# Keys and values in plain fp32 instead of three split products, with a weight ring of eleven slots

## The chip, the cores and the metric

The kernel runs on all 8 NeuronCores of one Trainium2 chip. Every core runs the same program on its own 32 of the 256 tokens; the cores do not exchange data. The metric is the device time of the slowest core in microseconds (us). Each core has five engines that are named here as the profile names them: PE (TensorE), DVE (VectorE), ACT (ScalarE), POOL (GpSimd) and SP (SyncE, which here only issues transfers), and 16 DMA engines.

## The reference

One transformer layer, all in fp32, for x of 256 tokens by 2048 and a memory of 256 tokens by 2048:

```
h = x @ w_in                                  # queries, keys, values of three attentions, gates, merge gates
o_a = differential attention                  # 8 heads, keys k_diff, values
o_b = compressed + selected + window attention  # 16 heads in 4 groups, keys k_nsa, values
o_m = attention over the memory               # 4 heads; keys and values from mem @ w_mem_kv
y = sum over 3 branches( sigmoid(merge) * (branch @ w_branch) ) @ w_out
x = layer_norm(ALPHA * x + y)
x = layer_norm(ALPHA * x + peer_ffn(x))
```

`peer_ffn` scores each token against 128 + 128 keys for each of 8 heads, picks 16 experts for each head, gathers a row of 2048 numbers of `peer_u` for every pick, takes the dot product with x, and mixes the rows of `peer_v` of the same picks.

The products with the keys' and values' weights are the only ones that every core needs for all 256 tokens. All others are for its own 32.

## The kernel before

**Weights.** All weight matrices are cut into 176 pieces of 128 x 2048 fp32 (1 MB), in the order in which they are used (`STREAM`, lines 82 to 91). SP copies them in that order into a ring of `RING` = 8 slots (line 355). Piece n goes to slot n % RING, and from the ninth on SP first waits until piece n - RING has been multiplied (semaphore `s_used`). The order is: 12 rounds of three light pieces and one key piece; 8 rounds of one heavy piece (4 keys, 4 values) and three or four light ones; 8 groups of two `merge2` pieces, with a value piece ahead of every other group; six groups of `cmp`, `wv_mem` and `up_mem` pieces, with a value piece ahead of the first, third, fourth and fifth; then the rest of `up_*`, `w_out`, and `wq0`, `wq1`.

**Light pieces.** PE multiplies a light piece for the core's 32 tokens: four matmuls of a 128 x 32 stationary and a 128 x 512 moving tile, each into its own 32 partitions (`bands`, line 619), as plain fp32. In the trace one fp32 matmul is two records.

**Heavy pieces.** The 16 key pieces and 12 value pieces (`HEAVY`) are multiplied with all 256 tokens. Both factors are split into a high half (rounded to the type fp32r, which ScalarE's copy does) and a low half (the difference). For x this is done once (ACT copies into `x_hi`, DVE subtracts into `x_lo`). For each weight piece it is done in two halves: ACT copies 128 x 1024 numbers into `w_hi` (`high`, line 400), POOL subtracts (`low_ring`, line 372), and PE multiplies hi*hi, hi*lo and lo*hi (`heavy`, lines 657 and 660). A key piece has 16 chunks of a 128 x 128 stationary and 256 moving columns, thus 48 matmuls; a value piece has 4 chunks times 2 token tiles with 512 moving columns, thus 24 matmuls. `w_hi` is one buffer of the size of a slot; ACT may overwrite it only when PE has used its half.

**Order on ACT.** The calls `high(n)` stand in ACT's program among its other work, and every engine works in the order of its program. One of them matters below: `high(25)` stands ahead of the gelu of the compressed attention's hidden rows (lines 523 and on), and PE needs these rows for the transposes of line 821, which stand between `wv_mem` pieces 1 and 2.

**The expert stage.** After the second half of `wq` pieces has begun, PE scores the first of two heads, DVE picks 16 experts (ends on line 1225), and POOL issues an indirect DMA (line 386) of 1 MB for each pick. 32 picks of `u_tab` and 32 of `v_tab` go through `NEST` slots: 5 spare ones (free from the start) and the 8 of the ring (each free when its last weight piece has been multiplied), 13 in all; later ones wait until the dot product (DVE, line 1241) or the mixing (PE, line 984) has used a slot.

Of the kernel before, what the change touches and what calls it, by code (L numbers as in the profile page):

```python
# [25 lines left out]
F32R = mybir.dt.float32r  # L26
# [33 lines left out]
RING = 8  # L60
# [36 lines left out]
O_XH = O_XT + 4096  # L97
O_WH = O_XH + 4096
O_M1 = O_WH + HW
# [25 lines left out]
def build(nc, x_t, packed, x_own, mem_t, stream, gate_lam, onehot_tab, keys_t, ln_params, band_id, u_tab, v_tab, out):  # L125
    ctx = ExitStack()
    with ctx:
# [5 lines left out]
        def place(name, dt, first, end):  # L133
# [4 lines left out]
        split_parts = [place("low_ring", F32R, O_RING, O_XT), place("split_x", F32R, O_XT, O_WH),  # L138
                       place("high_weights", F32R, O_WH, O_M1)]

        def cut(pieces, off, n, height):
            first, _, tensor = next(x for x in pieces if x[0] <= off and off + n <= x[1])
            return tensor[0:height, off - first:off - first + n]
# [4 lines left out]
        def at(off, n, height=P):  # L148
            return cut(parts, off, n, height)

        def at_r(off, n):
            return cut(split_parts, off, n, P)
# [3 lines left out]
        x_hi, x_lo = at_r(O_XH, DC * T), at_r(O_XT, DC * T)  # L156
        ring_lo = [at_r(O_RING + s * HW, HW) for s in range(RING)]
        w_hi = at_r(O_WH, HW)
# [111 lines left out]
        assert work[0] <= O_XT + 3 * HW  # L270
        spare = [at(O_M1, HW), at(O_M1 + HW, HW), at(O_R, HW), at(O_XT + 3 * HW, HW), at(O_WH, HW)]
# [10 lines left out]
        s_gath = [sem(f"experts_landed_{s}") for s in range(RING + 5)]  # L282
        s_used = sem("slots_multiplied")
        s_hi, s_split, s_half = sem("weights_high_ready"), sem("weight_halves_split"), sem("first_halves_multiplied")
        s_xt = [sem(f"x_t_landed_{q}") for q in range(2)]
        s_xhi, s_xlo = sem("x_high_ready"), sem("x_low_ready")
# [54 lines left out]
        def used_by(name, i):  # L341

            return SLOT[name, i] + 1
# [17 lines left out]
        def _(pool):  # L361
# [28 lines left out]
        def _(act):  # L390
# [15 lines left out]
            def high(n):  # L406

                slot = SLOT[HEAVY[n]] % RING
                act.wait_ge(s_ring[slot], 16 * (SLOT[HEAVY[n]] // RING + 1))
                for h in range(2):  # L410
                    part = slice(h * (HW // 2), (h + 1) * (HW // 2))

                    if n and h == 0:
                        act.wait_ge(s_half, n)
                    elif n:
                        act.wait_ge(s_used, used_by(*HEAVY[n - 1]))
                    copy(w_hi[:, part], ring[slot][:, part]).then_inc(s_hi, 1)

# [5 lines left out]
            for q in range(4):  # L424
                part = slice(q * 1024, (q + 1) * 1024)
                act.wait_ge(s_xt[q // 2], 16)
                copy(x_hi[:, part], xt[:, part]).then_inc(s_xhi, 1)
            high(0)
            for n in range(3):
                high(n + 1)  # L430
                key_copy(n)
# [10 lines left out]
            high(4)  # L442
# [8 lines left out]
            high(5)  # L451
# [3 lines left out]
            for n in range(5, 11):  # L455
                high(n + 1)
                key_copy(n)
            act.wait_ge(s_used, used_by("q", DC - 1))
            copy(q_sb, ps[:, 1, :], scale=A_DQK ** -0.5).then_inc(s_q, 1)
            for n in range(11, 14):  # L460
                high(n + 1)
                key_copy(n)
# [17 lines left out]
            for n in range(14, 16):  # L480
                high(n + 1)
                key_copy(n)
            merge_gate(0, 0)
            high(17)
            high(18)
            act.wait_ge(s_mmx, 1)
            act.activation(e_mem, ps[:, 4, 0:T], ACT.Exp, bias=mem_nmx, accum_out=mem_sum).then_inc(s_mexp, 1)
            high(19)
# [19 lines left out]
            high(20)  # L508
# [3 lines left out]
            high(21)  # L512
            high(22)
            high(23)
            value_copy(1)
            high(24)
            merge_gate(2, 0)
            high(25)
# [19 lines left out]
            high(26)  # L538
# [7 lines left out]
            high(27)  # L546
# [61 lines left out]
        def _(pe):  # L608
# [17 lines left out]
            def keys_of_all(name, i, bank):  # L626
                w = landed(name, i).rearrange("p (c n) -> p c n", c=DC)
                for c in range(DC):
                    last = pe.matmul(ps[:, bank, 0:T], w[:, c, :], xt[:, c, :], start=c == 0, stop=c == DC - 1)
                last.then_inc(s_used, 1)  # L630

# [5 lines left out]
            def heavy(name, i):  # L637

                at_n = HEAVY.index((name, i))
                slot = SLOT[name, i] % RING  # L640
# [8 lines left out]
                hi, lo = (w.rearrange("p (c n) -> p c n", c=chunks) for w in (w_hi, ring_lo[slot]))  # L649
                for h in range(2):  # L650
                    pe.wait_ge(s_split, 2 * at_n + h + 1)
                    for c in range(h * chunks // 2, (h + 1) * chunks // 2):
                        for w, x in ((hi, xh), (hi, xl), (lo, xh)):
                            first, final = w is hi and x is xh, w is lo
# [13 lines left out]
            for n in range(12):  # L668
# [37 lines left out]
                if n == 0:  # L706
                    pe.wait_ge(s_xlo, 4)
# [649 lines left out]
```

## Time and profile before

| | |
|---|---|
| time, median of 3 runs | 789.98 us (789.46 to 791.2) |
| the profiled execution | 788.92 us; span of its slowest core 787.1 us (core 7), of the others 782.8 to 786.8 us |
| PE, DVE, ACT, POOL busy | 489.8, 153.8, 113.7, 221.7 us |
| moved by DMA, one core | 259.99 MB, mean 330 GB/s |

The span is the time from a core's first to its last instruction. Busy time is that of the engine's own work; a busy PE is not one at its peak, as matmuls overlap.

### The profile page before, as it was taken

Reading aid. Unit: us, or ns where it says so; the run is one execution under the profiler, and the core shown is the slowest. Engines: PE = TensorE matmul, PEld = TensorE weight load, DVE = VectorE, ACT = ScalarE, POOL = GpSimd, SP = SyncE. Lnnn points to the kernel's source line nnn. Section 1 sums busy time; section 2 is a strip of 40 time slices with the busy share of each in tenths; the row PEclk is TensorE's granted clock in tenths of the full one; section 3 lists DMA queues with packets and bytes.
Section 4 is the critical chain, followed back from the end, with each engine's and each line's share of the span. In section 5 each row is a group of like instructions: output and inputs, shape, how many; then the busy total and the mean of one; then the engine's idle time right before and its main releaser. Section 6 shows DMA issues by size and latency. Waiting matters only on the chain.

```text
span 787.1 us, 7481 instructions; the slowest of 8 cores (782.8 to 787.1 us)
## 1 busy us (share of the span) xinstructions
PE 489.8 (62%) x3279; PEld 258.0 (33%) x3279; DVE 153.8 (20%) x273; ACT 113.7 (14%) x186; POOL 221.7 (28%) x127
## 2 busy tenths in 40 slices
PE   0398759888969958977499578556640000166555
PEld 0177547667745634535265011002210000000000
DVE  1100000100001081100212000001249987500001
ACT  2113121213131132111333000001010000000000
POOL 0124243426242224222240000000065883322200
PEclk9998988999989988988799556556655555555555
DMA  8999999999999999999989999999999999999994
GB/s 266 341 341 341 321 327 341 336 341 342 330 345 337 343 331 341 337 341 336 332 276 343 339 347 344 324 344 345 341 318 334 345 343 341 336 337 341 341 328 177
DMA packets 36673, 259.99 MB, mean 330 GB/s; under 512 B 4063, under 2 KB 4892, under 8 KB 5404
## 3 DMA queue, kind: packets, MB, share of 16 engines
q1 hardware_dynamic: 25920, 187.57, 70.3%
q0 software_dynamic: 9216, 67.11, 25.0%
q10 hardware_dynamic: 1504, 4.82, 2.0%
q8 instruction: 26, 0.43, 0.2%
q14 instruction: 7, 0.06, 0.0%
HBM read 259.20 MB, written 0.29 MB: 330 GB/s over the span
## 4 chain that ended last, share of the span: by engine, by line
DMA 66%; PE 21%; POOL 6%; ACT 2%; DVE 2%; issue 1%; SPq 0%; POOLq 0%; ACTq 0%
DMA raw_ring<-in_stream 48%; DMA raw_ring<-in_v_tab,work 14%; PE ps L660 8%; PE ps L657 6%; DMA raw_ring<-in_u_tab,work 4%; POOL low_ring L372 4%; PE ps L619 3%; ACT high_weights L400 2%; POOL raw_ring L386 2%; PE ps L827 1%; PE ps L739 1%; POOL main L386 1%; PE ps L984 1%; DVE main L1241 1%; POOL work L386 1%
## 5 line engine op out<-in xcount | busy, mean ns | idle before, releaser
L372 POOL TENSOR_TENSOR low_ring<-raw_ring,high_weights 128x1024 fp32r<-128x1024 f32 x56 | 131.4, 2365 | 281.6 <-ACT high_weights L400 281.5
L619 PE MATMUL ps<-raw_ring,main 128*32 128x512 f32 x832 | 129.0, 725 | 39.3 <-DMA raw_ring<-in_stream 38.1
L660 PE MATMUL ps<-split_x,high_weights 128*128 128x256 f32 x512 | 110.1, 316 | 33.4 <-POOL low_ring L372 33.1
L984 PE MATMUL ps<-raw_ring,main 128*32 128x512 f32 x176 | 41.6, 1037 | 122.8 <-DVE main L1245 99.1
L660 PEld LDWEIGHTS ps<-split_x,high_weights 128*128 128x128 f32 x512 | 93.3, 223 | 47.1 <-issue 45.4
L400 ACT ACTIVATE high_weights<-raw_ring 128x1024 fp32r<-128x1024 f32 x56 | 56.4, 1051 | 270.5 <-DMA raw_ring<-in_stream 261.8
L660 PE MATMUL ps<-split_x,low_ring 128*128 128x256 f32 x256 | 79.7, 311 | 0.0
L657 PE MATMUL ps<-high_weights,split_x 128*128 128x512 f32 x192 | 60.6, 442 | 28.0 <-POOL low_ring L372 28.0
L386 POOL DMA_INDIRECT main<-in_u_tab,work x9 | 16.8, 1870 | 169.7 <-DVE work L1225 160.7
L619 PEld LDWEIGHTS ps<-raw_ring,main 128*32 128x32 f32 x832 | 21.6, 118 | 116.4 <-DMA raw_ring<-in_stream 81.7
L660 PEld LDWEIGHTS ps<-split_x,low_ring 128*128 128x128 f32 x256 | 57.0, 222 | 0.0
L984 PEld LDWEIGHTS ps<-raw_ring,main 128*32 128x32 f32 x176 | 4.4, 139 | 158.6 <-DVE main L1245 99.5
L657 PEld LDWEIGHTS ps<-high_weights,split_x 128*128 128x128 f32 x192 | 40.4, 216 | 42.7 <-issue 19.1
L400 ACT ACTIVATE main<-ps 128x256 f32<-128x256 f32 (+4 forms) x64 | 24.9, 420 | 120.1 <-PE ps L634 36.4
L1241 DVE CUSTOM_DVE_ANT_0 main<-raw_ring,main 128x2048 f32<-128x2048 f32 x17 | 39.0, 2292 | 7.6 <-DMA raw_ring<-in_u_tab,work 6.4
L386 POOL DMA_INDIRECT raw_ring<-in_v_tab,work x22 | 25.2, 1146 | 39.9 <-PE ps L984 28.4
L968 PE MATMUL ps<-raw_ring,main 128*32 128x256 f32 x256 | 24.6, 534 | 13.7 <-DMA raw_ring<-in_stream 13.7
L657 PE MATMUL ps<-low_ring,split_x 128*128 128x512 f32 x96 | 32.8, 426 | 0.0
L1167 DVE SCALAR_TENSOR_TENSOR main<-main,ps 128x512 f32<-128x512 f32 x2 | 1.4, 688 | 145.8 <-PE ps L984 96.6
L386 POOL DMA_INDIRECT raw_ring<-in_u_tab,work x17 | 27.6, 1622 | 4.6 <-issue 4.3
L676 PE MATMUL ps<-raw_ring,main 128*32 128x256 f32 x128 | 9.7, 444 | 25.9 <-DMA raw_ring<-in_stream 25.9
L582 ACT ACTIVATE main<-main 128x512 f32<-128x512 f32 x2 | 1.4, 724 | 147.1 <-DVE main L1170 147.1
(176 smaller groups left out, 360.8 us busy)
## 6 DMA issues: line engine op xcount, KB each, us to landing
raw_ring<-in_stream SPq DMA_DIRECT2D x176, 1024.0 KB, 19.8
work<-in_x_t SPq DMA_DIRECT2D x2, 1024.0 KB, 13.3
main<-in_mem_t ACTq DMA_DIRECT2D x1, 2048.0 KB, 18.8
main<-in_keys_t ACTq DMA_DIRECT2D x1, 1024.0 KB
main<-bias_rows ACTq DMA_DIRECT2D x4, 192.0 KB, 19.6
main<-in_packed SPq DMA_DIRECT2D x1, 631.0 KB, 19.9
main<-in_gate_lam ACTq DMA_DIRECT2D x1, 512.0 KB, 9.6
raw_ring<-in_v_tab,work POOLq DMA_INDIRECT x22, 38.0
```

Of the source, the lines that this page charges most:

```text
L372: pool.tensor_tensor(ring_lo[slot][:, part], ring[slot][:, part], w_hi[:, part].bitcast(F32), ALU.subtract).then_inc(s_split, 1)
L386: pool.indirect_dma_start(nest[m % NEST], None, table, bass.IndirectOffsetOnAxis(ap=pick_u[:, m % PICKS:m % PICKS + 1], axis=0)).then_inc( ...
L400: return act.activation(dst, src, ACT.Copy, **kw)
L619: last = pe.matmul(ps[ROWS * j:ROWS * (j + 1), bank, :], rows_t, w[:, BAND * j:BAND * (j + 1)], start=first, stop=final)
L657: last = pe.matmul(ps[:, 2 + t, :], x[:, 4 * (i % 4) + c, t * P:(t + 1) * P], w[:, c, :], start=first and i % 4 + c == 0, stop=final and i ...
L660: last = pe.matmul(ps[:, 2 + at_n % 2, 0:T], w[:, c, :], x[:, c, :], start=first and c == 0, stop=final and c == DC - 1)
L676: last = pe.matmul(ps[ROWS * j:ROWS * (j + 1), 4, 0:M_DH], xq[:, 2 * i + c, :], w[:, c, M_DH * j:M_DH * (j + 1)], start=i + c == 0, stop=i ...
L739: last = pe.matmul(ps[:, 4, 0:T], r_t[:, c, :], memt[:, c, :], start=c == 0, stop=c == DC - 1)
L827: last = pe.matmul(ps[ROWS * m:ROWS * (m + 1), 1, 0:M_DH], r_t[:, 2 * k + c, ROWS * m:ROWS * (m + 1)], w[:, c, M_DH * m:M_DH * (m + 1)], s ...
L968: last = pe.matmul(ps[ROWS * j:ROWS * (j + 1), 1 + h, 0:T], rows_of[:, c % 4, c // 4, :], w[:, k, T * j:T * (j + 1)], start=c == 0, stop=c ...
L984: last = pe.matmul(ps[ROWS * j:ROWS * (j + 1), 0, :], spread[:, m, :], nest[g % NEST][:, BAND * j:BAND * (j + 1)], start=m == 0, stop=m == ...
L1241: dve.tensor_tensor_reduce(dot_out, nest[m % NEST], x_rep, 1.0, 0.0, ALU.mult, ALU.add, hidden[:, m:m + 1]).then_inc(s_dot, 1)
```

## The change

Keys and values are multiplied as plain fp32: one matmul for each chunk (16 for a key piece, 8 for a value piece) straight from the ring and from `xt`. PE waits for the landing of the piece itself. The calls of `high`, POOL's subtractions, the split of x on ACT and DVE, their semaphores and buffers (`x_hi`, `w_hi`) go. The ring has 11 slots. The scratch tiles of the expert stage move down in the `work` part, two of the five spare slots of the gathers go (so `NEST` is 3 + 11 = 14), and `ln_in` is now in the place of spare slot 2 (`O_R`), which it leaves before the gathers.

```diff
-RING = 8
+RING = 11
...
-        work = [O_XT + HW + P]
-        ln_in = at(O_XT, HW, BANDS).rearrange("p (k n) -> p k n", k=4)
-        band_sb = at(O_XT + HW, P, BANDS)
+        work = [O_XT + P]
+        ln_in = at(O_R, HW, BANDS).rearrange("p (k n) -> p k n", k=4)
+        band_sb = at(O_XT, P, BANDS)
...
-        spare = [at(O_M1, HW), at(O_M1 + HW, HW), at(O_R, HW), at(O_XT + 3 * HW, HW), at(O_WH, HW)]
+        spare = [at(O_M1, HW), at(O_M1 + HW, HW), at(O_R, HW)]
...
-            for n, (name, i) in enumerate(HEAVY):
-                slot = SLOT[name, i] % RING
-                for h in range(2):
-                    part = slice(h * (HW // 2), (h + 1) * (HW // 2))
-                    pool.wait_ge(s_hi, 2 * n + h + 1)
-                    pool.tensor_tensor(ring_lo[slot][:, part], ring[slot][:, part], w_hi[:, part].bitcast(F32),
-                                       ALU.subtract).then_inc(s_split, 1)
...
-            high(25)
...
-                hi, lo = (w.rearrange("p (c n) -> p c n", c=chunks) for w in (w_hi, ring_lo[slot]))
-                for h in range(2):
-                    pe.wait_ge(s_split, 2 * at_n + h + 1)
-                    for c in range(h * chunks // 2, (h + 1) * chunks // 2):
-                        for w, x in ((hi, xh), (hi, xl), (lo, xh)):
...
+                w = landed(name, i).rearrange("p (c n) -> p c n", c=chunks)
+                for c in range(chunks):
+                    if name == "v":
+                        for t in range(TT):
+                            last = pe.matmul(ps[:, 2 + t, :], x_of[:, 4 * (i % 4) + c, t * P:(t + 1) * P], w[:, c, :],
+                                             start=i % 4 + c == 0, stop=i % 4 == 3 and c == 3)
+                    else:
+                        last = pe.matmul(ps[:, 2 + at_n % 2, 0:T], w[:, c, :], x_of[:, c, :], start=c == 0,
+                                         stop=c == DC - 1)
+                last.then_inc(s_used, 1)
...
                 if n == 0:
-                    pe.wait_ge(s_xlo, 4)
+                    pe.wait_ge(s_xt[0], 16)
+                    pe.wait_ge(s_xt[1], 16)
```

## Rows read from the trace of the kernel before

**Rows 1.** The page: DMA share and rate in 40 slices.

```profile
DMA  8999999999999999999989999999999999999994
GB/s 266 341 341 341 321 327 341 336 341 342 330 345 337 343 331 341 337 341 336 332 276 343 339 347 344 324 344 345 341 318 334 345 343 341 336 337 341 341 328 177
```

**Rows 2.** The page: the chain that ended last, by engine.

```profile
DMA 66%; PE 21%; POOL 6%; ACT 2%; DVE 2%; issue 1%; SPq 0%; POOLq 0%; ACTq 0%
```

**Rows 3.** Windows of core 7; "x" counts instructions; last columns TensorE clock, DMA share, rate.

```profile
120.00:360.00 240.00, 198.25 (x1284) 134.37 (x1283) 33.25 (x66) 51.06 (x72) 82.78 (x36) 0.91 1.00 339
420.00:560.00 140.00, 92.33 (x546) 23.39 (x548) 6.86 (x15) 13.17 (x29) 0.00 (x0) 0.62 1.00 342
...
396.00:400.00 4.00, 4.00 (x31) 2.87 (x33) 0.00 (x0) 0.59 (x1) 0.00 (x0) 1.00 0.72 289
400.00:404.00 4.00, 3.96 (x65) 2.54 (x57) 0.49 (x3) 1.80 (x3) 3.46 (x2) 1.00 0.72 238
404.00:408.00 4.00, 4.00 (x20) 3.27 (x18) 2.48 (x8) 0.53 (x2) 1.26 (x1) 1.00 0.93 244
408.00:412.00 4.00, 4.00 (x30) 1.88 (x28) 0.00 (x0) 2.06 (x2) 2.53 (x2) 1.00 0.99 287
412.00:416.00 4.00, 4.00 (x20) 3.20 (x18) 2.45 (x6) 1.10 (x4) 2.19 (x1) 1.00 1.00 313
```

**Rows 4.** The same windows of core 0, which stood at 786.8 us.

```profile
400.00:404.00 4.00, 4.00 (x68) 2.24 (x66) 0.00 (x0) 1.82 (x2) 3.07 (x2) 1.00 0.51 141
```

**Rows 5.** The same window of core 1.

```profile
400.00:404.00 4.00, 3.96 (x34) 3.00 (x26) 2.31 (x9) 0.91 (x3) 2.57 (x2) 1.00 1.00 414
```

**Rows 6.** SP's transfers of weights around the gap: start us, us, what.

```profile
392.08 0.33 SPq L355 DMA_DIRECT2D raw_ring<-in_stream  x1
...
399.25 0.33 SPq L355 DMA_DIRECT2D raw_ring<-in_stream  x1
```

**Rows 7.** Timeline of ACT and PE; in brackets idle time before and its releaser.

```profile
383.84 2.01 ACT L400 ACTIVATE high_weights<-raw_ring 128x1024 fp32r<-128x1024 f32 x2 [25.41 <-DMA raw_ring<-in_stream]
...
387.16 0.77 ACT L523 ACTIVATE main<-ps 60x256 f32<-60x256 f32 x2
...
387.98 0.47 PE L821 MATMUL ps<-main 60*128 60x60 f32 x4 [10.18 <-ACT main L523]
```

**Rows 8.** Pieces of the chain, in order of time: start us, us, what.

```profile
58.85 1.07 ACT high_weights L400
...
62.47 8.46 PE ps L660 x48
...
129.75 5.96 PE ps L660 x48
...
258.97 7.11 PE ps L739 x32
266.07 5.47 PE ps L657 x24
```

**Rows 9.** PE by line and shape: busy us, mean ns of one.

```profile
L773 PE MATMUL ps<-main 128*128 128x512 f32 x16 | 7.1, 599 | 0.0
```

**Rows 10.** One light piece at either clock, from the chain.

```profile
125.59 1.00 PE ps L619 x8
...
481.40 1.98 PE ps L619 x8
```

**Rows 11.** Windows of core 7 in which PE works without a pause.

```profile
300.00:320.00 20.00, 20.00 (x90) 11.33 (x89) 2.77 (x4) 2.39 (x3) 4.66 (x2) 1.00 1.00 342
```

**Rows 12.** The first gather, and windows of core 7 around it.

```profile
574.84 1.09 POOL L386 DMA_INDIRECT main<-in_u_tab,work  x1 [160.65 <-DVE work L1225]
...
574.00:577.00 3.00, 1.93 (x16) 0.59 (x16) 0.49 (x3) 0.00 (x0) 1.89 (x2) 0.50 0.80 333
577.00:580.00 3.00, 1.93 (x16) 0.59 (x16) 0.00 (x0) 0.00 (x0) 2.19 (x4) 0.50 0.78 262
```

**Rows 13.** The chain's last transfer.

```profile
740.55 37.74 DMA raw_ring<-in_v_tab,work
```

More of the change, by code:

```diff
@@ L137, in build @@
         parts = [place("raw_ring", F32, O_RING, O_XT), place("work", F32, O_XT, O_M1), place("main", F32, O_M1, SB)]
[L138 to L143, printed above, removed]
         ps = ctx.enter_context(nc.psum_tensor("ps", [P, 8, 512], F32))
@@ L148, in at @@
         def at(off, n, height=P):
-            return cut(parts, off, n, height)
-        def at_r(off, n):
-            return cut(split_parts, off, n, P)
+            first, _, tensor = next(x for x in parts if x[0] <= off and off + n <= x[1])
+            return tensor[0:height, off - first:off - first + n]
         ring = [at(O_RING + s * HW, HW) for s in range(RING)]
         xt = at(O_XT, DC * T)
-        x_hi, x_lo = at_r(O_XH, DC * T), at_r(O_XT, DC * T)
-        ring_lo = [at_r(O_RING + s * HW, HW) for s in range(RING)]
-        w_hi = at_r(O_WH, HW)
         memt = at(O_M1, DC * T).rearrange("p (c t) -> p c t", c=DC)
@@ L281, in build @@
         s_ring = [sem(f"weights_landed_{s}") for s in range(RING)]
-        s_gath = [sem(f"experts_landed_{s}") for s in range(RING + 5)]
+        s_gath = [sem(f"experts_landed_{s}") for s in range(RING + 3)]
         s_used = sem("slots_multiplied")
-        s_hi, s_split, s_half = sem("weights_high_ready"), sem("weight_halves_split"), sem("first_halves_multiplied")
         s_xt = [sem(f"x_t_landed_{q}") for q in range(2)]
-        s_xhi, s_xlo = sem("x_high_ready"), sem("x_low_ready")
         s_pack, s_gatelam, s_table, s_mem, s_late = (sem(n) for n in (
@@ L404, in _ @@
             act.dma_start(memt, mem_t).then_inc(s_mem, 16)
-            def high(n):
-                slot = SLOT[HEAVY[n]] % RING
-                act.wait_ge(s_ring[slot], 16 * (SLOT[HEAVY[n]] // RING + 1))
-                for h in range(2):
[L411 to L417, printed above, removed]
             def key_copy(n):
@@ L422, in key_copy @@
                 copy(dst[:, i, :], ps[:, 2 + n % 2, 0:T]).then_inc(s_kev, 1)
[L424 to L428, printed above, removed]
             for n in range(3):
-                high(n + 1)
                 key_copy(n)
@@ L624, in own @@
                 bands(name, i, bank, xq[:, i, :], i == 0, i == DC - 1)
[L626 to L630, printed above, removed]
             def transposes(bank, src, done):
@@ L648, in heavy @@
                 chunks = 4 if name == "v" else DC
-                hi, lo = (w.rearrange("p (c n) -> p c n", c=chunks) for w in (w_hi, ring_lo[slot]))
-                for h in range(2):
-                    pe.wait_ge(s_split, 2 * at_n + h + 1)
-                    for c in range(h * chunks // 2, (h + 1) * chunks // 2):
-                        for w, x in ((hi, xh), (hi, xl), (lo, xh)):
-                            first, final = w is hi and x is xh, w is lo
-                            if name == "v":
-                                for t in range(TT):
-                                    last = pe.matmul(ps[:, 2 + t, :], x[:, 4 * (i % 4) + c, t * P:(t + 1) * P], w[:, c, :],
-                                                     start=first and i % 4 + c == 0, stop=final and i % 4 == 3 and c == 3)
-                            else:
-                                last = pe.matmul(ps[:, 2 + at_n % 2, 0:T], w[:, c, :], x[:, c, :],
-                                                 start=first and c == 0, stop=final and c == DC - 1)
-                    last.then_inc(s_used if h else s_half, 1)
-            xh, xl = (x.rearrange("p (c t) -> p c t", c=DC) for x in (x_hi, x_lo))
+                w = landed(name, i).rearrange("p (c n) -> p c n", c=chunks)
[8 more added lines that the diff above has]
+                last.then_inc(s_used, 1)
+            x_of = xt.rearrange("p (c t) -> p c t", c=DC)
             pe.wait_ge(s_pack, 16)
@@ L997, in link @@
                 dve.wait_ge(s_v, chain[0])
-            for q in range(4):
-                part = slice(q * 1024, (q + 1) * 1024)
-                dve.wait_ge(s_xhi, q + 1)
-                dve.tensor_tensor(x_lo[:, part], xt[:, part], x_hi[:, part].bitcast(F32),
-                                  ALU.subtract).then_inc(s_xlo, 1)
             dve.wait_ge(s_pack, 16)
```

22 lines of the change are left out of this document (1 added, 21 removed).

## The prediction

> **What bounds the kernel now.** I read the page's DMA lines first, then its chain of waits, then windows of several cores, then the timeline where the windows show a gap.
>
> The DMA lines have a 9 in 37 of 40 slices, and most slices read 336 to 345 GB/s [rows 1]. The chain that ended last is DMA for 66% [rows 2]. Two long windows with quite different work beside the transfers have the same rate: 339 GB/s while keys and values are multiplied, 342 with light pieces only, both at share 1.00 [rows 3]. So the core is bound by its transfers from about 4 us to 778 us (740.55 + 37.74, the last landing [rows 13]). It ends 9 us later, at 787.1, after the last expert and the norm, and the change touches neither. An edit on PE, ACT or POOL then moves the end only if it closes a gap in the transfers or opens one. The reader is to look in the last two columns of the windows for a share below 1.
>
> There are two such gaps. The large one is at 396 to 416 us of core 7: shares 0.72, 0.72, 0.93, 0.99, 1.00 and rates 289, 238, 244, 287, 313 [rows 3]. SP issued a piece at 392.08 and the next at 399.25, so for 7.2 us nothing was added to the queue [rows 6]. SP was waiting for used slots, and PE had used none because it stood still for 10.18 us until 387.98, waiting for ACT's gelu (line 523). ACT had been idle for 25.41 us in `high(25)`, whose weights landed only at 383.84 [rows 7]. A wait for one piece thus stopped PE on work that had nothing to do with it. The small gap is at 574 to 580 us, shares 0.80 and 0.78: the weight pieces run out just before the first gathers, issued from 574.84 on, begin to move [rows 12].
>
> **The price of the gap.** Taken by rate, against 341: (52 + 103 + 97 + 54 + 28) GB/s x 4 us = 1336 KB, or 3.9 us. Taken by share: (0.28 + 0.28 + 0.07 + 0.01) x 4 = 2.6 us. Core 0 has nearly the same span (786.8). Its gap is shorter, and its main window of 4 us runs at share 0.51 and 141 GB/s [rows 4], which is 2.0 us by share and 2.3 us by rate. If each core gets back its own gap, core 7 comes to 783.2 to 784.5 and core 0 to 784.5 to 784.8. The slowest core would then be core 0. I take the lower end for it, 784.5, a gain of 2.6 us over 787.1.
>
> One more row bears on this. In the window in which core 0 moves 141 GB/s, core 1 moves 414 at share 1.00 [rows 5]: what one core leaves, its neighbour takes. If only the pair's sum counts, the two cores together lost 682 - 555 = 127 GB/s in that window (682 is twice 341), which is 0.7 us. That is the first rival.
>
> The Trainium skill says the same of the memory (HBM Reference, Specifications): two cores share the bandwidth of their domain, and one alone measures well above its share. By that rule the trace agrees as to the sharing, and the gain would be that of the rival, some 1 us, in place of 2.6.
>
> **What goes.** (a) The stall of ACT in `high(25)`: the gelu starts when the `cmp` pieces are used, needs its 0.77 us and a table load, and PE has two `wv_mem` pieces to do meanwhile. The 10.18 us fall to nearly 0. No work is queued behind a new wait: the only waits added are those of PE for the landing of the heavy pieces and of x, which its old wait for POOL had inside it. (b) The split ahead of each heavy piece: from ACT's copy at 58.85 to the first matmul at 62.47 are 3.6 us [rows 8], 28 times. That is hidden behind the ring's slots already and earns nothing by itself, since the transfers run at 1.00 beside it [rows 3]. (c) The work of splitting x on ACT and DVE: hidden, 0.
>
> **What comes.** A key piece becomes 16 fp32 matmuls with 256 columns. The trace has exactly such work in line 739: 16 matmuls (32 records), 7.11 us, full clock [rows 8]. A value piece becomes 8 fp32 matmuls with 512 columns, as in line 773: 7.1 us [rows 9]. They replace 5.96 us (8.46 where the clock was low) and 5.47 us. So PE has 1.1 us more for a key piece and 1.6 us more for a value piece: 16 x 1.1 + 12 x 1.6 = 37 us of work more, and 28 x 3.6 us of waits less.
>
> Is there room? A piece takes 1.049 MB / 341 GB/s = 3.07 us to arrive. The first 12 rounds are 48 pieces, 147 us; PE needs 12 x 7.1 + 36 light ones at 1.0 [rows 10] + 7 of transposes and gate logits = 128. From there to the last value piece there are 77 pieces, 237 us; PE needs 16 x 7.1 = 114, 61 light ones of 0.9 to 1.8 at about 62 in all, and an estimated 35 for the rest, of which the two memory products of lines 739 and 773 are 14.2 and transposes and scores 21: 211. So at full clock PE is busy for 339 of 384 us, 0.88. It stays off the path, and the waits ahead of a key piece shrink to about 12.3 - 10.1 = 2.2 us a round.
>
> (d) The ring: 11 slots hold 33.8 us of transfers in place of 24.6. Even a stall of 10 us as the one above would now leave 9 us more in the queue. So the gap has two causes and the change takes both away; either alone would most likely do.
>
> (e) The gathers: 3 spare slots in place of 5, but 14 in all in place of 13. The first pick needs the scores that PE computes behind `wq1` 1. So by then the 3 spare slots and those of `wq0` 5 to 7 and `wq1` 0 and 1 are free, 8 in place of 5 + 2 = 7. Cost 0. The small gap at 574 to 580 stays: it is set by the distance from landing of `wq1` 1 to the pick, which goes through PE, ACT and DVE work that isn't changed. It costs (0.20 + 0.22) x 3 = 1.3 us; were it closed too, the gain would be 3.9.
>
> (f) `ln_in` in another place, fewer instructions: 0.
>
> Sum: 788.92 - 2.6 = 786.3 for an execution like the profiled one. Its time lies 1.06 us below the median of the runs, so the same gain from the median gives 787.4. Bounds of the likeliest case: gain 1.5 (one gap by share, another core becoming the slowest) to 5 (3.9 and most of the small gap), so 785 to 788.5.
>
> **Rivals.**
>
> 1. *The gap was shared away.* The gain is 0.7 to 1 us as worked out above, or another core with no gap of its own was at the limit anyway. For it: the cores span 782.8 to 786.8, and a neighbour moved 414 GB/s. Against it: the two slowest cores both show the gap, the fastest ones hardly. Time 789.1, no change. Chance 0.2.
>
> 2. *PE becomes the bound (slower).* The place is the stretch from the first key piece to the last value piece. The 339 us of full-clock work fit into 384 us only if the granted clock stays high. With the ring's cushion (10 slots of 3.07 = 31 us beside the one in work) the mechanism decides below a mean clock of 339 / 415 = 0.82. At 0.78 PE needs 435 us, 20 more than there is with the cushion, and the time is 790 + 20 - 2.6, about 807. For it: after a pause of at least 3.6 us PE took 8.46 us for a key piece in place of 5.96 [rows 8]. Light pieces alone run at 1.98 us, half clock, in the later stretch [rows 10]. Against it: with no pause the clock is 1.00 for 20 us at a time [rows 11], the mean over 120 to 360 us is 0.91 with all its pauses [rows 3], the pauses get shorter, and a PE that falls behind has none, so its clock comes back. Chance 0.12.
>
> 3. *Both gaps close.* The deeper queue also smooths the stretch at 574 to 580 and slices such as 318 and 324 [rows 1]. Gain 5, time 785. Chance 0.13.
>
> The forecast itself has 0.55.
>
> **How the numbers follow.** What differs by less than 0.2% (1.6 us) can't be told from no change here, so faster means below 788.4. Faster: 0.13 of rival 3 and 0.5 of the forecast, 0.64 with a small part of rival 1. Same: 0.05 of the forecast and most of rival 1, 0.23. Slower: rival 2 and a little for a mild form of it, 0.13. The range is 784.5 to 791.5: it holds the forecast, rivals 1 and 3, and a mild rival 2, and leaves out its full form.
>
> **What would show it.** In the windows of the changed kernel, 396 to 416 us at share 1.00 and about 340 GB/s on all cores, and no PE wait of line 821's transposes beyond 1 us. Key and value pieces at 7.1 us each. PE clock of at least 0.88 over 120 to 360. A share of about 0.8 still there for some 5 us before the first gathers. The last landing at about 775. The prediction is wrong if a window before 420 us has a share under 0.95, if PE is busy without a pause there, or if the rate outside the gaps isn't that of before.

## The result and the profile after

The changed kernel takes 793.0 us in the median of 10 runs (790.47 to 794.33), the kernel before 789.12 us on the same chip (10 runs, 788.28 to 791.2). The ratio is 1.0038, with an interval of 1.0026 to 1.0051. It is slower, by more than the 0.2% that can be told from no change. The forecast was 787.4 and faster, so its sign and its range are both wrong. The profiled execution took 793.15 us. Its slowest core is core 3 with a span of 791.3 us, 4.2 us more than the 787.1 of core 7 on which [rows 1 to 3] rest; the others have 785.0 to 790.8.

The page of the changed kernel, core 3: DMA share and rate in 40 slices, the chain by engine, and the issue line of the weights, whose last number is the median time from issue to landing.

```profile
DMA  8999999999999999999999999999959999999995
GB/s 260 344 337 341 321 331 340 341 332 340 339 343 335 340 334 336 346 331 340 341 336 339 337 338 343 344 323 342 325 184 319 345 343 344 330 336 340 341 336 222
...
DMA 68%; PE 21%; POOL 6%; DVE 2%; issue 2%; another core or an unknown queue 1%; ACT 0%; SPq 0%; POOLq 0%
...
raw_ring<-in_stream SPq DMA_DIRECT2D x176, 1024.0 KB, 31.2
```

The dip of before (276 in the 21st slice, [rows 1]) is gone: 336 stands there. A deeper one has come up in the 30th slice, 184 GB/s, where before had 318. That is at about 573 to 593 us, where the weights end and the gathers begin. The windows of core 3 show both places; the last three columns are the TensorE clock, the DMA share and the rate.

```profile
120.00:360.00 240.00, 218.39 (x1063) 116.97 (x1062) 30.50 (x66) 17.46 (x37) 0.00 (x0) 0.95 1.00 338
...
396.00:400.00 4.00, 2.10 (x38) 0.86 (x31) 0.00 (x0) 0.00 (x0) 0.00 (x0) 1.00 0.95 332
400.00:404.00 4.00, 2.62 (x12) 1.62 (x13) 1.89 (x10) 0.91 (x3) 0.00 (x0) 0.54 0.99 324
404.00:408.00 4.00, 4.00 (x7) 1.50 (x6) 0.00 (x0) 0.00 (x0) 0.00 (x0) 0.61 1.02 352
...
568.00:572.00 4.00, 3.44 (x42) 1.67 (x44) 0.37 (x2) 0.77 (x2) 0.00 (x0) 0.63 0.84 320
572.00:576.00 4.00, 2.31 (x28) 0.63 (x20) 3.79 (x22) 0.00 (x0) 0.00 (x0) 0.80 0.36 154
576.00:580.00 4.00, 3.00 (x28) 1.19 (x32) 3.76 (x10) 0.00 (x0) 0.00 (x0) 0.50 0.15 63
580.00:584.00 4.00, 2.93 (x30) 0.73 (x24) 0.40 (x3) 0.00 (x0) 2.71 (x3) 0.50 0.21 47
584.00:588.00 4.00, 2.49 (x18) 0.75 (x17) 0.00 (x0) 0.68 (x2) 3.06 (x4) 0.50 0.94 326
```

Against 0.72 at 396 to 404 us in [rows 3] the share is 0.95 and 0.99. Against 0.80 and 0.78 for 6 us in [rows 12] it is 0.36, 0.15 and 0.21 for 12 us. The same windows of the same core, in the kernel before:

```profile
572.00:576.00 4.00, 2.66 (x24) 0.99 (x28) 0.58 (x3) 0.00 (x0) 2.52 (x3) 0.50 0.49 164
576.00:580.00 4.00, 3.15 (x28) 0.79 (x20) 0.00 (x0) 0.00 (x0) 3.19 (x4) 0.50 1.00 344
580.00:584.00 4.00, 0.69 (x2) 0.29 (x2) 0.00 (x0) 0.48 (x2) 2.92 (x5) 0.50 0.99 307
```

Up to the end of the weights the stages run as forecast. Timeline of core 3 after the change, with the idle time ahead and its releaser in brackets:

```profile
373.91 0.77 ACT L464 ACTIVATE main<-ps 60x256 f32<-60x256 f32 x2 [15.96 <-PE ps L738]
378.27 0.33 PE L750 MATMUL ps<-main 60*128 60x60 f32 x4
...
576.47 1.93 PE L897 MATMUL ps<-raw_ring,main 128*32 128x256 f32 x16 [0.77 <-DMA raw_ring<-in_stream]
...
580.29 0.17 DVE L1147 CAST work<-work 128x16 uint32<-128x16 f32 x1
580.75 1.08 POOL L360 DMA_INDIRECT main<-in_u_tab,work  x1 [579.52 <-DVE work L1147]
...
581.41 1.94 PE L897 MATMUL ps<-raw_ring,main 128*32 128x256 f32 x16 [0.54 <-DMA raw_ring<-in_stream]
583.87 1.94 PE L897 MATMUL ps<-raw_ring,main 128*32 128x256 f32 x16 [0.53 <-DMA raw_ring<-in_stream]
```

The gelu (now line 464) runs at 373.91 instead of 387.16, waits for PE and not behind a split, and the transposes (now line 750) come at once, with no 10.18 us ahead of them [rows 7]. The last `wq` pieces are multiplied one by one as they land, until 585.8 us, though from 572 us on few engines were still busy. And the first gather is issued at 580.75, 5.9 us later than in [rows 12]. So the last landing is at 744.31 + 39.28 = 783.59 us by the last transfer of the chain, against 778.29 [rows 13].

### What holds the end of the weights

The share says that engines are idle there, the timeline says that pieces still come in. Both are true, since a transfer is not one thing. Each piece raises its semaphore 16 times, once for each of its 16 shares, and the trace records every one. The piece counts as landed at the sixteenth. Computed from these records, in us from the start of the core's span:

| piece | after, core 3: first share | thirteenth | last | before, core 7: first | thirteenth | last |
|---|---|---|---|---|---|---|
| 20 | 84.6 | 86.4 | 89.8 | 84.6 | 86.1 | 88.3 |
| 100 | 334.1 | 339.9 | 345.2 | 335.8 | 339.3 | 343.0 |
| 140 | 461.3 | 470.3 | 477.1 | 468.9 | 469.7 | 471.8 |
| 175 (the last) | 570.2 | 576.6 | 583.8 | 576.0 | 577.3 | 580.0 |

After the change the first share of the last piece is there 5.8 us earlier than before, and its last share 3.8 us later. Most engines are ahead of where they were; the piece waits for the ones that are behind. Their lag, last share less first, I call the spread. Its median over the 8 cores, by pieces:

| kernel | 10-30 | 60-90 | 90-120 | 120-150 | 150-170 | 170-176 |
|---|---|---|---|---|---|---|
| before | 3.2 | 5.4 | 6.8 | 4.3 | 4.9 | 5.5 |
| after | 3.4 | 6.7 | 8.9 | 12.6 | 14.6 | 14.4 |

In the kernel before the spread also grows up to piece 120, and then it falls, just at the gap of 396 to 416 us. My reading of this: while the queue is empty, the engines that are ahead stop and the late ones draw level. The gap that I wanted closed would then be where the kernel before paid for the spread, and the changed kernel pays at the end of the weights. The experiments test it. The first picks need `wq1` 1, piece 169, whose last share lands at 568.4 us after the change (core 3) and at 562.4 before (core 7).

The Trainium skill has the two facts under this (DMA: Bandwidth & Descriptors, Why a DMA increments its semaphore by 16 and not by 1): the engines of one transfer finish independently, each adds 1 when its own data is there, and "only the full 16 means 'all data landed'". The trace agrees: on core 3 there are 16 events for each piece, up to 19.8 us apart (piece 130; 16.8 for piece 170).

### The profile page after: what moved, and what is told of

Its sections match the earlier page's. It is cut to its first block, busy times and chain, and to the rows that moved or that the text cites. A ratio compares the mean times of both kernels' runs of the same rounds, so it can differ in the third digit from the quotient of the medians.

```text
span 791.3 us, 6628 instructions; the slowest of 8 cores (785.0 to 791.3 us)
## 1 busy us (share of the span) xinstructions
PE 521.9 (66%) x2927; PEld 231.1 (29%) x2927; DVE 144.5 (18%) x269; ACT 55.8 (7%) x126; POOL 99.9 (13%) x71
## 4 chain that ended last, share of the span: by engine, by line
DMA 68%; PE 21%; POOL 6%; DVE 2%; issue 2%; another core or an unknown queue 1%; ACT 0%; SPq 0%; POOLq 0%
DMA raw_ring<-in_stream 54%; DMA raw_ring<-in_v_tab,work 15%; PE ps L588 8%; PE ps L585 4%; POOL raw_ring L360 4%; PE ps L558 3%; POOL main L360 2%; PE ps L702 1%; PE ps L738 1%; PE ps L913 1%; PE ps L604 0%; PE ps L897 0%; PE ps L650 0%; PE ps L631 0%
## 5 line engine op out<-in xcount | busy, mean ns | idle before, releaser
L588 PE MATMUL ps<-work,raw_ring 128*128 128x256 f32 x512 | 127.0, 411 | 19.2 <-DMA raw_ring<-in_stream 19.2
L588 PEld LDWEIGHTS ps<-work,raw_ring 128*128 128x128 f32 x512 | 105.0, 208 | 48.7 <-issue 30.1
L585 PE MATMUL ps<-raw_ring,work 128*128 128x512 f32 x192 | 93.8, 646 | 8.3 <-DMA raw_ring<-in_stream 8.3
L360 POOL DMA_INDIRECT main<-in_u_tab,work x9 | 16.8, 1867 | 593.7 <-DVE work L1147 579.5
L585 PEld LDWEIGHTS ps<-raw_ring,work 128*128 128x128 f32 x192 | 38.8, 206 | 60.1 <-issue 55.3
L1163 DVE CUSTOM_DVE_ANT_0 main<-raw_ring,main 128x2048 f32<-128x2048 f32 x23 | 52.7, 2292 | 4.6 <-DMA raw_ring<-in_u_tab,work 1.4
L360 POOL DMA_INDIRECT raw_ring<-in_v_tab,work x26 | 36.7, 1412 | 36.6 <-PE ps L913 32.0
L360 POOL DMA_INDIRECT raw_ring<-in_u_tab,work x23 | 36.4, 1583 | 6.2 <-issue 6.2
L897 PE MATMUL ps<-raw_ring,main 128*32 128x256 f32 x256 | 25.5, 548 | 11.5 <-DMA raw_ring<-in_stream 11.4
L1163 DVE CUSTOM_DVE_ANT_0 main<-main 128x2048 f32<-128x2048 f32 x9 | 20.6, 2292 | 2.3 <-DMA main<-in_u_tab,work 1.4
L913 PE MATMUL ps<-main 128*32 128x512 f32 x48 | 11.6, 1061 | 8.1 <-DMA main<-in_v_tab,work 8.1
L567 PE MATMUL ps<-main 128*128 128x128 f32 x73 | 12.9, 315 | 4.1 <-DVE main L1085 1.6
```

Of the source, the lines that this page charges most:

```text
L360: pool.indirect_dma_start(nest[m % NEST], None, table, bass.IndirectOffsetOnAxis(ap=pick_u[:, m % PICKS:m % PICKS + 1], axis=0)).then_inc( ...
L567: last = pe.transpose(ps[:, bank, s * P:(s + 1) * P], src[:, s * P:(s + 1) * P], ident)
L585: last = pe.matmul(ps[:, 2 + t, :], x_of[:, 4 * (i % 4) + c, t * P:(t + 1) * P], w[:, c, :], start=i % 4 + c == 0, stop=i % 4 == 3 and c == 3)
L588: last = pe.matmul(ps[:, 2 + at_n % 2, 0:T], w[:, c, :], x_of[:, c, :], start=c == 0, stop=c == DC - 1)
L897: last = pe.matmul(ps[ROWS * j:ROWS * (j + 1), 1 + h, 0:T], rows_of[:, c % 4, c // 4, :], w[:, k, T * j:T * (j + 1)], start=c == 0, stop=c ...
L913: last = pe.matmul(ps[ROWS * j:ROWS * (j + 1), 0, :], spread[:, m, :], nest[g % NEST][:, BAND * j:BAND * (j + 1)], start=m == 0, stop=m == ...
```

## Experiments

The theory that these test is that of the spread: what bounds a core is the share that lands last; the spread grows while the queue never runs dry, and is paid at the next gap. Its rivals: the eleven slots as such do it; PE's 37 us of added work does it; the new places of the expert stage's tiles do it; or it is chance, in one execution or between the cores of a pair. The experiments ran on four chips, on which the kernel before took 797.4, 787.2, 786.0 and 786.0 us, so each ratio is against runs of before on its own chip. The number is that ratio of times, with its 95% interval; above 1 is slower than before. "Loss" is the time a stretch lost against a rate of 341 GB/s; it can be a little below 0, since a core moves up to 358 GB/s while its neighbour moves less.

### Fewer slots, or a shorter queue at the end

Ring of 8 slots, all else as after (the freed slots serve the gathers):

```diff
-RING = 11
-O_XT = O_RING + RING * HW
+RING = 8
+O_XT = O_RING + 11 * HW
```

> The changed kernel with a ring of 8 slots; the three freed slots serve as spare slots of the gathers (14 in all, as in the change). Theory A (drift: the 16 shares of a transfer land further and further apart the more pieces may be outstanding, so the weights' last landings and the first pick come late and most DMA engines idle meanwhile): the last landing of a piece trails its first share by about 5 us as before, the stretch before the first gathers loses 1 to 2 us of transfers and not 10, the gap at 400 us stays away or small because ACT no longer waits, time 785 to 788 us. Theory B (plain fp32 makes PE late): slow as the changed kernel, 793. Theory C (the new layout of the expert stage): 793 too.

Measured: 1.0028 (1.0009 to 1.0047).

Ring of 10 slots, likewise:

> The changed kernel with a ring of 10 slots, 14 slots for gathers. Theory A: between ring 8 and ring 11, 790 to 792 us, and a spread of the 16 shares between 5 and 14 us. Theory B and C: 793, as ring 11.

Measured: 1.0042 (1.0021 to 1.0063).

Eleven slots, but from piece 132 on only 8, or only 5, may be outstanding:

```diff
-                    sp.wait_ge(s_used, n - RING + 1)
+                    sp.wait_ge(s_used, n - (RING if n < 132 else 8) + 1)
```

> The changed kernel, except that from piece 132 on SP lets only 8 pieces be outstanding in its ring of 11; nothing else differs. Theory A: the spread of the 16 shares falls to about 5 us before the expert stage, the stretch ahead of the first gathers loses 1 to 2 us, 785 to 788 us. Theories B and C: 793, since PE's work and the expert stage are those of the changed kernel.

> As the one before, with 5 outstanding pieces from piece 132 on. Theory A: a spread of some 3 us, the gap ahead of the gathers gone, 784 to 787 us, unless 15 us of transfers no longer cover PE's pauses around the norm (8 us) and the transfers get gaps there: then 788 or more. Theories B and C: 793.

Measured: 1.0022 (1.0005 to 1.0038) with 8, 1.0026 (1.0008 to 1.0043) with 5. With 5 the spread of the last pieces falls to 1.4 us, and the gap ahead of the gathers is gone, as two windows of core 0 show:

```profile
540.00:560.00 20.00, 12.99 (x126) 5.73 (x126) 1.57 (x3) 3.64 (x8) 0.00 (x0) 0.61 0.78 255
560.00:605.00 45.00, 20.99 (x188) 7.41 (x180) 8.34 (x34) 1.92 (x5) 13.25 (x14) 0.50 0.99 333
```

But 540 to 560 us, where PE waits for the first layer norm, now runs at 255 GB/s on this core: 5.0 us lost there (3.9 in the mean of the cores) for 1.1 us at 560 to 605. The price moved and stayed, and removing the spread with a dry queue earned nothing.

That the spread goes with the gap ahead of the gathers is seen in all kernels whose picks come where they came before. Over the 72 cores of nine executions (before, after, and those below called after again, before again, gap put in, gap taken out, gradual, half the chunks, ring of 8 again), the loss at 560 to 605 us is 1.1 us in the mean where the spread of pieces 165 to 175 is under 5 us, 1.9 at 5 to 8, 4.9 at 8 to 12, and 8.1 (5.3 to 10.9) above 12.

No kernel of this group came out faster than before, though the spread theory had expected it of three of the four. The one with 8 slots is not clearly better than that with 10, which speaks against the number of slots as the cause. Its spread was smaller, 7.7 us against 12.0 for the last pieces, so it was run once more (below).

### The same kernels again, a gap put in, the gap taken out

```diff
+                    sp.wait_ge(s_used, n - (6 if 128 <= n < 152 else RING) + 1)
```

is the gap put back into the changed kernel. Taken out of the kernel before, by moving ACT's split of piece 25 behind the gelu:

```diff
             merge_gate(2, 0)
-            high(25)
...
             nsa_exp(1)
+            high(25)
```

> The changed kernel, unaltered, beside the next three on one chip: the reference for all variants of it. Theory A (drift of the DMA engines' shares): spread of the 16 landings of a piece grows to some 14 us, 4 to 10 us of transfers lost ahead of the gathers, 0.3 to 0.5% slower than before.

> The kernel before, unaltered, for its trace on this chip. Ratio 1.000. Spread of the 16 landings 5 to 7 us, a gap of some us at 390 to 425 us and 1 to 3 us lost ahead of the gathers.

> The changed kernel, except that SP lets only 6 pieces be outstanding for pieces 128 to 151 (light pieces only), and 11 before and after. Theory A: the spread falls to 3 us or less by piece 152 and has no time to grow again, so the 4 to 10 us lost ahead of the gathers shrink to 1 or 2; the 11 slots again cover the norm, where a limit of 5 to the end had lost 2 to 5 us; the narrow stretch itself may cost 1 to 2 us. Time 3 to 5 us under the changed kernel, at or 1 us under before. If the late picks have another cause: as the changed kernel.

> The kernel before, with the one call high(25) of ACT moved behind the compressed attention's gelu and two exponentials, so that PE is not held up there. If the gap at 396 to 416 us costs the end what it loses (the prediction's step): 2 to 3 us faster, ratio 0.997. If it is made up for elsewhere (the neighbour core, or the engines drawing level again in the pause): ratio 1.000, with the gap gone from the windows and more lost ahead of the gathers.

Measured: after again 1.0026 (1.001 to 1.0041), before again 0.9989 (0.9978 to 1.0001), gap put in 1.001 (0.9996 to 1.0023), gap taken out 1.0004 (0.9992 to 1.0015).

The last one is the forecast's own mechanism, alone. Windows of core 0, first of the kernel before in its first profiled execution:

```profile
390.00:425.00 35.00, 34.96 (x264) 22.15 (x257) 8.67 (x32) 14.12 (x39) 10.07 (x5) 0.94 0.94 308
560.00:605.00 45.00, 17.17 (x164) 6.34 (x156) 17.95 (x73) 4.71 (x8) 12.34 (x13) 0.54 0.96 326
```

and with the split moved:

```profile
390.00:425.00 35.00, 30.44 (x205) 18.87 (x204) 9.50 (x24) 10.03 (x21) 9.39 (x4) 0.89 0.98 340
560.00:605.00 45.00, 16.24 (x164) 6.07 (x156) 21.90 (x76) 4.71 (x8) 14.64 (x14) 0.58 0.88 297
```

The gap of 390 to 425 is closed (308 to 340 GB/s), and 560 to 605 falls from 326 to 297: 5.8 us lost in place of 2.0. The whole time is unchanged. That is the failure of the forecast with ring, PE work and buffers as they were. Not every core pays so: cores 1 and 3 lose nothing at either place and end at 780.3 and 779.8 us, while their neighbours 0 and 2 end at 785.5 and 783.9.

These two executions are from different chips, and core 0 of before again, on the chip of the moved split, has neither gap:

```profile
390.00:425.00 35.00, 34.20 (x285) 21.77 (x285) 8.72 (x24) 12.12 (x29) 9.45 (x4) 1.00 1.00 344
560.00:605.00 45.00, 12.34 (x114) 4.19 (x114) 24.05 (x77) 3.94 (x6) 16.51 (x15) 0.54 0.98 338
```

So one core says little. In the mean of the 8 cores of that chip, the moved split lowers the loss at 390 to 425 from 1.0 to -0.2 us, leaves that at 560 to 605 (2.1 and 2.2), and the mean span goes from 783.1 to 782.8. The slowest core stays where it was (785.7 and 785.5), since the largest loss ahead of the gathers rises from 3.8 to 5.8 us. The gap itself was also smaller here than in the execution that I priced: 1.3 us on the slowest core.

With the gap put in, the reverse happens. Core 7:

```profile
390.00:425.00 35.00, 31.51 (x180) 13.26 (x178) 6.78 (x24) 5.96 (x17) 0.00 (x0) 0.90 0.90 306
560.00:605.00 45.00, 15.08 (x146) 5.54 (x146) 27.31 (x81) 4.71 (x8) 20.57 (x17) 0.54 1.00 342
```

It loses 3.6 us in the middle and none ahead of the gathers; its spread falls from 10.6 us (piece 120) to 3.0 (piece 140). Core 1 of the same execution lost 0.6 in the middle and 5.4 at the end. Core 2 lost nothing at either place, kept a spread of 3.5 to 4.2 us from piece 80 on (medians of ten pieces), and was the fastest (777.6 us): the spread does not have to grow. Against after again, on the same chip, the gap put in lowers the mean time by 1.5 us and not by the 3 to 5 that were expected, and the two intervals overlap. Chance falls as the whole explanation: the second run of after is slower again.

### Earlier picks, and a gradual limit

If the pick is what waits for the late share, PE can score the first heads before `wq1` starts:

```diff
-                    if h and i == 0:
+                    if h == 0 and i == 7:
                         peer_queries_t(0)
-                    if h and i == 1:
                         key_scores(0)
```

This edit was made to the changed kernel, to the kernel before, and to the one with the moved split. A fourth kernel lowers the number of outstanding pieces of the changed one from 11 to 6 step by step over pieces 130 to 146, and restores 11 from 156 on.

> The changed kernel, except that PE transposes and scores the first head's picks right behind the last piece of wq0, two pieces (6.1 us of transfers) earlier than in the change. Theory A (what sets the end is the stretch in which the weights have run out and the gathers can't start, made longer by the drift of the shares): the first gather comes about 5 us earlier, the transfers lost ahead of the gathers fall from 3 to 10 us to 0 to 4, 3 to 4 us faster than the changed kernel, 0.1 to 0.3% faster than before. Theory B (the loss of the change lies in PE's plain fp32 work): as the changed kernel, 0.26 to 0.38% slower than before.

> The same edit in the kernel before. Theory A: its loss of 0.4 to 4 us ahead of the gathers goes on most cores, 1 to 2 us faster than before, ratio 0.998. Theory B says nothing.

> The kernel before with high(25) moved behind the gelu (which by itself gained nothing) and the early scores. Theory A: with the stretch ahead of the gathers covered, the gap at 400 us now counts, 3 to 4 us faster than before, ratio 0.995 to 0.996. If the gap at 400 us costs nothing in any case: as the early scores alone.

> The changed kernel, except that the number of pieces allowed outstanding falls step by step from 11 to 6 over pieces 130 to 146 and is 11 again from piece 156. Theory A: spread of the 16 landings 3 to 5 us from piece 156 on, no gap at 390 to 425 as in the abrupt form, loss ahead of the gathers 0 to 3 us, ratio to before 0.997 to 0.999. If drawing the engines level costs as many transfers as it saves: 1.001 as the abrupt form.

Measured: 1.0004 (0.9987 to 1.0021), 0.9993 (0.9978 to 1.0009), 0.9995 (0.9979 to 1.0011) and 1.0016 (1.0 to 1.0032). The gradual limit left a spread of 9 us. None of the four beats the kernel before, where the spread theory had expected 0.998 of the second and 0.995 to 0.996 of the third. The changed kernel with early picks can't be told from before, against 1.0026 and 1.0038 without them. But the changed kernel was not run on this chip, and the nearest to it that was, the one with the gradual limit, is at 1.0016 with an interval that overlaps: that the early picks take the loss away is likely and not shown. Windows of core 0 of the changed kernel with early picks, then one of core 5:

```profile
560.00:605.00 45.00, 11.44 (x98) 3.85 (x98) 22.84 (x56) 3.95 (x6) 21.36 (x18) 0.50 0.99 340
...
766.00:770.00 4.00, 2.88 (x16) 0.20 (x8) 0.00 (x0) 0.00 (x0) 0.00 (x0) 0.50 0.25 102
770.00:774.00 4.00, 2.13 (x14) 0.50 (x10) 1.16 (x4) 0.30 (x1) 0.00 (x0) 0.78 0.00 0
...
560.00:605.00 45.00, 15.86 (x150) 5.28 (x142) 21.31 (x75) 4.33 (x7) 14.84 (x15) 0.54 0.93 311
```

The gap ahead of the gathers is closed on cores 0 to 3, which end at 778.7 to 779.9 us; cores 4 to 7 still lose 1.1 to 3.9 us there and end at 784.5 to 785.1. And the late share is not made good: the gathers keep a spread of 6.7 us to their end (2.5 in the kernel before), and the last transfer's first and last shares land at 767.5 and 773.7 us in the mean of the cores (before again, on another chip: 772.2 and 774.3). The share of 0.25 at 766 is this wait. The lag is paid again, now at the very end.

The two kernels with the old ring and early picks show the whole account, on one chip and in the mean of the 8 cores. With the gap of 400 us in its place, 2.4 us are lost at 390 to 425 (5.7 on core 0), 1.0 at 560 to 605, and 2.9 from 765 us to the last landing. With the split moved as well these are 0.0, 0.9 and 4.3. The losses up to the last landing add up to 12.3 us in both, and the mean spans are 782.5 and 782.7. Of the 2.4 us that closing the gap gave back, 1.4 are in the longer end, and 1.1 are at 425 to 560 us, where the kernel with the gap had run a little above 341 GB/s. A gap taken out of the stream, with the place ahead of the gathers covered too, earned nothing.

### Half of the matmuls, and the ring of 8 on another chip

The changed kernel with every second chunk of the key and value pieces left out of the products:

```diff
-                for c in range(chunks):
+                for c in range(0, chunks, 2):
...
-                                             start=i % 4 + c == 0, stop=i % 4 == 3 and c == 3)
+                                             start=i % 4 + c == 0, stop=i % 4 == 3 and c == chunks - 2)
...
-                                         stop=c == DC - 1)
+                                         stop=c == chunks - 2)
```

> The changed kernel with every second chunk of the key and value pieces left out of the product (8 in place of 16 matmuls for a key piece, 4 in place of 8 for a value piece); the transfers are those of the change. Theory A (the loss comes with the deeper ring, through the drift of the shares and the late gathers): with 100 us less work on PE still slower than before, ratio 1.002 to 1.004, the spread of the 16 landings 9 us or more, 3 to 10 us lost ahead of the gathers. Theory B (plain fp32 on PE costs it): ratio 0.998 to 1.000.

> Plain fp32 with a ring of 8 slots once more (14 slots for gathers), on the chip of the next and the previous one. If the depth of 11 is the cause of the loss: ratio 1.000 to 1.001, loss ahead of the gathers as before. If plain fp32 has a share of its own in it: some 1 to 3 us of transfers lost at 270 to 300 us, behind the memory product of line 668, and ratio 1.002 to 1.003.

> The same with the first head's scores two pieces earlier. If ring 8 loses ahead of the gathers: 1 to 2 us faster than the one before it. If it loses at 270 to 300: no faster.

Measured: half the chunks 1.0028 (1.0014 to 1.0042), ring of 8 again 1.0035 (1.0022 to 1.0048), ring of 8 with early picks 1.0024 (1.001 to 1.0037). Core 6 with half the chunks:

```profile
120.00:360.00 240.00, 177.68 (x848) 82.28 (x846) 29.87 (x66) 17.07 (x36) 0.00 (x0) 0.85 1.00 340
560.00:605.00 45.00, 12.33 (x142) 4.80 (x134) 32.40 (x85) 4.33 (x7) 25.33 (x20) 0.61 0.89 291
```

PE is busy for 178 of 240 us, 40 less than after the change, and nothing is gained, so PE's work is not the cause. The ring of 8 has the loss too, with a spread of 9.6 us, so the number of slots is not the cause either. With the early picks it is 1.2 us faster in the mean, as was expected, but the two intervals overlap. A possible reason, which no run tests, is that with plain fp32 a slot is released sooner and more evenly, and 8 slots are enough to keep the queue from running dry.

The second run with 8 slots holds the cleanest comparison, since its cores differ. Core 2 first, then core 6:

```profile
300.00:390.00 90.00, 84.48 (x448) 35.88 (x450) 10.03 (x22) 9.16 (x25) 0.00 (x0) 0.88 0.98 332
560.00:605.00 45.00, 11.29 (x114) 3.85 (x106) 23.84 (x77) 4.16 (x7) 17.21 (x16) 0.58 0.99 339
...
300.00:390.00 90.00, 79.38 (x401) 33.78 (x400) 10.02 (x22) 9.15 (x25) 0.00 (x0) 0.91 1.00 341
560.00:605.00 45.00, 15.63 (x164) 5.99 (x164) 27.58 (x81) 4.71 (x8) 20.64 (x18) 0.61 0.83 279
```

| core of this run | 0 | 1 | 2 | 3 | 4 | 5 | 6 | 7 |
|---|---|---|---|---|---|---|---|---|
| loss 270 to 390 us | -0.1 | -0.1 | 3.4 | 5.3 | 0.6 | 0.6 | 0.8 | 0.2 |
| spread at the last pieces | 9.3 | 10.6 | 2.4 | 3.1 | 10.1 | 9.3 | 11.3 | 11.4 |
| loss 560 to 605 us | 5.5 | 4.4 | 0.4 | 0.3 | 3.8 | 4.8 | 8.2 | 6.3 |

The two cores that lost time in the middle have a small spread and lose none at the end; the six that did not, lose it there. It is not a law, though. In the first run with 8 slots, core 0 lost 3.9 us at 280 to 300, its spread fell from 10.6 to 4.8 us, grew again to 8.8, and it lost 5.5 us at 560 to 605: it paid twice.

## Why the prediction was wrong

**What held.** The bound: both kernels wait for transfers, 66% and 68% of the chain. The gap and its cause: it is gone on all cores (loss at 390 to 425 us 2.7 to 4.0 us on four cores before, at most 0.7 after). "The 10.18 us fall to nearly 0" is so. The size of the pieces is what lines 739 and 773 gave [rows 8, 9]; pieces of the chain of core 3, start and us, first two key and then two value pieces:

```profile
74.31 7.10 PE ps L588 x32
...
114.73 9.94 PE ps L588 x32
...
295.59 9.94 PE ps L585 x16
...
316.67 6.87 PE ps L585 x16
```

7.1 and 6.9 at full clock, 9.94 where the granted clock was lower (0.72 and 0.71 in the second and third). The mean clock over 120 to 360 was 0.95 against the 0.88 that I asked for, and PE was busy for 218 of 240 us, 0.91 against an estimate of 0.88. Rival 2 did not come, and half of PE's heavy work left out changed nothing.

**The step that failed first** is the one from the gap to the end: "If each core gets back its own gap". The gap was treated as pure loss, since the rate on either side of it was whole. Moving the split alone closed it, and the time stayed at 1.0004 (0.9992 to 1.0015). The term of -2.6 us was 0 within 1.2 us. Two things are behind this. The term was taken from one execution, and in the one before again the slowest core had a gap of 1.3 us. And the slowest core of the kernel with the moved split loses 5.8 us ahead of the gathers in place of 3.8; with early picks the loss appears at the end of the gathers. Rival 1 gave the time of no change for another reason, sharing by pairs. Sharing is there (with the gap put in, core 2 moved 358 GB/s at 390 to 425 us while its neighbour lost 1.7 us), but it does not account for the two kernels with early picks, where the mean of all cores gained 2.4 us at the gap and nothing in the span. The rule of the Trainium skill (HBM Reference, Specifications), that two cores share the bandwidth of their domain, thus explained a neighbour's 414 GB/s and not the missing gain.

**The second** is (e), "the small gap at 574 to 580 stays: it is set by the distance from landing of `wq1` 1 to the pick". The distance did stay, but the landing moved, by 6.0 us on the cores compared. I read the time of a landing as the time of the transfer. Loss in 560 to 605 us by core, 0 to 7: before 2.0, 0.9, 0.8, 2.9, 0.4, 3.4, 1.6, 1.6; after 4.0, 5.7, 5.3, 10.8, 5.9, 10.0, 10.4, 5.7. Priced at 1.3 us, it cost 10.8 on the slowest core. In the mean of the cores it rose from 1.7 to 7.2 us, and in the pair of runs on another chip from 2.1 to 4.3. One of the forecast's own signs said so: "a share of about 0.8 still there for some 5 us" was 0.36, 0.15 and 0.21 for 12 us. By the windows, it is this term that turned no gain into a loss in that execution.

**A third** is rival 3, that a deeper queue smooths the end. The end became rougher, with a spread of 14.4 us in that execution and 9.5 in the second. By the experiments the depth is not the cause by itself (8 slots: 7.7 and 9.6), and (d), that 11 slots only give room, is not refuted in the time.

**Was it to be read from before?** In part. The median time from issue to landing of the weights was on its page, but it mixes the queue with the spread. The share of 0.80 ahead of the first gathers with transfers still outstanding was a sign: engines idle while a piece is due.

**What stays open.** If losses only moved, the ratio would be 1.000, as with the moved split. The changed kernel is at 1.0026 to 1.0038, and why is not settled. On one chip the mean of the cores' spans rose by 1.4 us (782.9 to 784.3) and the slowest core by 2.3 (785.3 to 787.6). It is not PE's work and not the depth. The early picks may take it away with 11 slots (1.0004, on a chip without a run of after) and not clearly with 8 (1.0024). That a spread of 9 to 14 us no longer fits behind the pick's chain, while 5 to 7 do, would account for it; that was argued from the landings, and no run isolates it. It also does not tell the kernels apart cleanly: the old split products with no gap had 6.6 us at the last pieces in one execution and 10.1 in the other (with early picks), plain fp32 with 8 slots had 7.7 and 9.6. Nor was the kernel before run with the new places of the scratch tiles, of `ln_in` and of the spare slots, so that rival is open; alone these places don't force a loss ahead of the gathers, as two cores that have them lose 0.3 and 0.4 us there. Nor do the records name the engine of a share, so whether it is always the same one that lags is not settled, nor why it lags.

## What to carry to other kernels

A transfer stream that looks full can hide a lag between the DMA engines, and a gap in it can be where that lag is paid; before a gap is counted as a gain, compare the first and the last of the 16 landings of the transfers on both sides of it. Judge a stage's end by the last share of its last transfer, not by the mean rate. Moving dependent work to an earlier piece can cover the gap behind that landing, but here the lag came back at the end of the stream, and no kernel came out ahead of the one before. And price a gap on several cores and executions: the mean over the 8 cores was 1.9 us in one trace of the kernel before and 1.0 in the other, and the forecast had priced 2.6.

## What the hardware showed that I had not expected

- The 16 shares of a 1 MB transfer land 3.2 to 3.4 us apart early on and 14.4 us apart 160 pieces later, in a stream whose DMA share is 0.99 or more in every 20 us from 20 to 560 us (core 3, changed kernel). A stretch that loses 3 to 4 us brings them back to 3 us (10.6 to 3.0 between pieces 120 and 140 of core 7, gap put in).
- Two executions of the same kernel drift differently (14.4 and 9.5 us at the last pieces), as do cores of one execution (9.9 to 16.7 us over pieces 165 to 175). Core 2 of the run with the gap put in stayed at 3.5 to 4.2 us from piece 80 on, without losing anything at the gap.
- A spread made by plain transfers is handed on to the indirect ones that follow without a pause (5.3 to 6.8 us in the median of 64 gathers with early picks, 2.3 in the kernel before).
- A matmul of plain fp32 with a 128 x 128 stationary costs the same for 4096 columns in either shape: 16 times 256 in 7.10 us, 8 times 512 in 6.87 us.
